# Five early weight casts on VectorE, an interleaved first norm, and column-tiled matmuls without drains

### What does this kernel compute?

```python
h = rms_norm(x, norm_g)                                  # x: (16, 2048, 1024) f32
proj = h @ w_in                                          # one combined input projection
c_val, c_gate, c_z, q, k, v, g_lr, g_r, m_conv, m_gla = split(proj)
u = c_val * sigmoid(c_gate)
u = depthwise_conv(u, conv_w, width=31, causal) + conv_b
y_conv = (silu(layer_norm(u)) * silu(c_z)) @ w_conv_out
z = g_lr @ gate_w2 + gate_b                              # rank 16
o = gated_linear_attention(q, k, v, log_sigmoid(z) / 16) # 4 heads, chunked, causal
y_gla = (rms_norm(o) * silu(g_r)) @ w_gla_out
y = sigmoid(m_conv) * y_conv + sigmoid(m_gla) * y_gla
out = rms_norm(x + y @ w_out) * final_g
```

### What does the change do?

Before the first tile, squares and evictions now alternate on ScalarE; after the third norm product VectorE casts unit 0, after the fourth it casts units 1 to 4 (before: units 0, 2 and 4 after all four products and the small constant casts on VectorE, units 1 and 3 on ScalarE after the gate). After every early cast the next load is put into the queue. The small constant casts, among them that of the gate's weights, follow on VectorE after these. The four drains of TensorE per tile are left out.

```diff
-        def cast_one(m):
+        def cast_one(m, eng=None):
             i, slot = staged.pop(m), m % NB
+            if eng is None:
+                eng = "dve" if m % 2 == 0 else "act"
...
-            elif m % 2 == 0:
+            elif eng == "dve":
...
+        def early_cast():
+            cast_one(pos["cast"], "dve")
+            pos["cast"] += 1
+            while load_one(pos["load"], 0):
+                pos["load"] += 1
...
         def gate_in(t):
             hbuf = t % 2
             bi = next_pbank()
-            S.op("pe", lambda e: e.drain())
             for kc in range(8):
...
-            S.op("pe", lambda e: e.drain())
             S.op("act", lambda e, bi=bi: e.activation(out=glr[:], in_=pb[bi][:], func=AF.Copy),
...
-            S.op("pe", lambda e: e.drain())
             for c in range(8):
                 conv_mm(t, c)
-            S.op("pe", lambda e: e.drain())
...
-        for s_ in range(4):
-            pre_sq(0, s_)
-        for s_ in range(4):
-            pre_mul(0, s_)
-            pre_pe(0, s_)
+        pre_sq(0, 0)
+        pre_sq(0, 1)
+        pre_mul(0, 0)
+        pre_mul(0, 1)
+        pre_pe(0, 0)
+        pre_sq(0, 2)
+        pre_mul(0, 2)
+        early_cast()
+        pre_pe(0, 1)
+        pre_sq(0, 3)
+        pre_mul(0, 3)
+        for _ in range(4):
+            early_cast()
+        pre_pe(0, 2)
+        pre_pe(0, 3)
```

### What does the profiler show before the change?

The page is one execution under the profiler, slowest core; times in us unless marked ns, Lnnn a source line. Parts: engine busy times, 40 slices in busy tenths (PEclk is TensorE's granted clock), DMA queues, the critical chain, the costliest instruction groups (busy, mean ns, idle before and its releaser), DMA issues.

```text
span 1533.7 us, 27762 instructions; the slowest of 8 cores (1520.6 to 1533.7 us)
## 1 busy us (share of the span) xinstructions
PE 1442.3 (94%) x8592; PEld 684.7 (45%) x8592; DVE 888.6 (58%) x1264; ACT 633.9 (41%) x1079; POOL 559.7 (36%) x664
## 2 busy tenths in 40 slices
PE   4668998999999999999999999999999999999997
PEld 2223443444544455444544444444544445444543
DVE  2258645676546765478536674376635675376633
ACT  5224844337643365423523353332534254232621
POOL 2116212434224432346224442254424352352523
PEclk9879999999999999999999999999999999999999
DMA  6997998986879779797796959697795958778561
GB/s 209 295 273 236 288 331 293 250 244 213 289 240 257 217 227 316 252 269 226 202 251 187 225 155 257 179 216 203 182 279 188 216 166 225 208 204 218 162 192 56
DMA packets 214639, 348.82 MB, mean 227 GB/s; under 512 B 67424, under 2 KB 100448, under 8 KB 214496
## 3 DMA queue, kind: packets, MB, share of 16 engines
q1 hardware_dynamic: 214352, 346.92, 79.4%
q0 software_dynamic: 144, 0.13, 0.1%
HBM read 259.81 MB, written 39.85 MB: 195 GB/s over the span
## 4 chain that ended last, share of the span: by engine, by line
PE 75%; DVE 6%; DMA 6%; SPq 5%; issue 3%; ACT 2%; POOL 1%; DVEq 0%; POOLq 0%; ACTq 0%
PE ps_pb L423 35%; PE ps_pb L433 13%; PE ps_pb L679 12%; PE ps_pb L834 7%; DMA sb_stg<-w 4%; PE ps_pb L541 4%; SPq L532 3%; DVE sb_U L547 2%; DVE sb_FP L554 1%; DMA sb_wn<-w_b 1%; SPq L378 1%; PE ps_pb L742 1%; PE ps_pb L751 1%; PE ps_pb L746 1%; DMA sb_U<-x 1%
## 5 line engine op out<-in xcount | busy, mean ns | idle before, releaser
L423 PE MATMUL ps_pb<-sb_hT,sb_wn 128*128 128x512 bf16 x2168 | 494.4, 383 | 14.7 <-DVE sb_wn L366 6.9
L423 PEld LDWEIGHTS ps_pb<-sb_hT,sb_wn 128*128 128x128 bf16 x2168 | 212.2, 99 | 268.3 <-issue 29.7
L423 PE MATMUL ps_pb<-sb_hT,sb_stg 128*128 128x512 bf16 x904 | 203.4, 379 | 1.0 <-ACT sb_yb L550 1.0
L679 PE MATMUL ps_pb<-sb_wn,sb_hT 128*128 128x512 bf16 x768 | 180.5, 392 | 23.9 <-ACT sb_wn L369 19.4
L433 PE MATMUL ps_pb<-sb_big,sb_wn 128*128 128x512 bf16 x728 | 168.9, 381 | 0.0
L978 POOL TENSOR_TENSOR sb_yb<-sb_FP 128x512 bf16<-128x512 f32 x64 | 81.1, 1267 | 181.0 <-DVE sb_FP L975 181.0
L423 PEld LDWEIGHTS ps_pb<-sb_hT,sb_stg 128*128 128x128 bf16 x904 | 87.9, 98 | 103.4 <-issue 2.4
L679 PEld LDWEIGHTS ps_pb<-sb_wn,sb_hT 128*128 128x128 bf16 x768 | 76.4, 100 | 123.9 <-issue 40.4
L556 POOL TENSOR_TENSOR sb_FP<-sb_FP,sb_yb 128x512 f32<-128x512 f32 x56 | 73.1, 1305 | 145.6 <-ACT sb_yb L550 145.6
L708 POOL TENSOR_SCALAR sb_Rbf<-sb_Tst,sb_gar 128x256 bf16<-128x256 f32 x128 | 66.7, 538 | 162.4 <-DVE sb_Tst L757 162.4
L589 POOL TENSOR_TENSOR sb_U<-sb_U,sb_FP 128x512 f32<-128x512 f32 x64 | 97.4, 1551 | 56.2 <-DVE sb_FP L575 56.2
(11 more groups left out here) (118 smaller groups left out, 2028.5 us busy)
## 6 DMA issues: line engine op xcount, KB each, us to landing
sb_wn<-w_b SPq DMA_DIRECT2D x354, 256.0 KB, 4.5
sb_stg<-w SPq DMA_DIRECT2D x152, 512.0 KB, 7.9
sb_stg<-w_b SPq DMA_DIRECT2D x198, 256.0 KB, 4.0
sb_big<-sb_u SPq DMA_DIRECT2D x256, 135.0 KB, 7.0
w_b<-sb_wn SPq DMA_DIRECT2D x88, 256.0 KB, 7.9
sb_U<-x SPq DMA_DIRECT2D x36, 512.0 KB, 7.1
out<-sb_U SPq DMA_DIRECT2D x32, 512.0 KB, 5.3
sb_xa<-x SPq DMA_DIRECT2D x28, 512.0 KB, 6.0
```

Of the source, the lines that this page charges most:

```text
L423: S.op("pe", lambda e, bi=bi, kc=kc, wap=wap: e.matmul(pb[bi][:], lhsT=wap[:, kc * 128:(kc + 1) * 128], rhs=hT[:, hbuf, kc, :], start=(kc ...
L679: S.op("pe", lambda e, bi=bi, kc=kc, s=s, wap=wap: e.matmul(pb[bi][:], lhsT=hT[:, hbuf, kc, s * 128:(s + 1) * 128], rhs=wap[:, (kc % 2) * ...
```

### What were the times without the change?

| what | before |
|---|---|
| time, median of 3 runs | 1537.07 us (1535.96 to 1540.56) |
| profiled execution, its own time | 1535.22 us |
| its span on the slowest core (core 7) | 1533.7 us |
| spans of the 8 cores | 1520.6 to 1533.7 us |
| TensorE matmul busy | 1442.3 us (94%) |
| VectorE / ScalarE / GpSimd busy | 888.6 / 633.9 / 559.7 us |
| HBM read / written by the core | 259.81 / 39.85 MB |

### Faster or slower?

New time over old: 0.9893, so faster.

| what | before | after |
|---|---|---|
| time, median of 5 runs | 1535.96 us (1534.09 to 1540.56) | 1522.06 us (1516.93 to 1525.76) |
| ratio, 95% interval | 1 | 0.9893 [0.9866, 0.9920] |
| span of the profiled execution, slowest core | 1533.7 us | 1523.5 us |
| spans of the 8 cores | 1520.6 to 1533.7 us | 1508.1 to 1523.5 us |
| TensorE matmul busy | 1442.3 us | 1441.1 us |

A forecast was written before the change was run, and what follows sets the result against it. The prediction took the kernel to be short of data in the first tile's start and TensorE-bound around the drains; 8 us from early casts plus 4 us from drains made 12 us, so 1525 us, range 1516 to 1533.

The forecast's parts named there:

- two terms: Start of the first tile, 7 to 9 us gained from early casts, counted as 8; left-out drains in all tiles, 4 us.
- the engine of the first casts: Start of first tile: with the first five casts on VectorE, units 5 to 9 and first write-backs start as staged units land.
- The size, 7 to 9 us for the casts: Start of first tile: gain counted from 9.4 us of lost transfer time between 22 and 34 us.
- the 8 us of the sum: Start of first tile: the gain of 7 to 9 us, entered as 8 in 8 + 4 = 12 us.
- Given back nearly whole.: First tile, later bound by transfers (share 1.06 from 70 to 90 us): transfer time won early should return nearly whole.
- The price, a gate some 1.5 us later: First tile's gate: its weights' cast stands behind unit 4's, so it starts some 1.5 us later; TensorE then finds unit 1 ready.
- The drains, 4 us: Around each convolution: 0.21 us idle before, 0.43 after, 0.64 x 8 tiles = 5.1 us; some may remain, so 4 us.

### Why was the prediction right?

The time was forecast at 1525 us, 12 us less than the 1537.07 us then measured, from two terms; it came to 1522.06 us, 13.9 us less than the 1535.96 us of five runs, inside the range. The main cause is the queue of weight loads: before, SyncE stood 10.9 us for ScalarE's cast of the second weight unit, which stands behind the gate's logarithm, and from 22 to 34 us 9.3 us of transfer time were lost (means of the cores). With the early casts and the new order alone, drains kept, the wait fell to 5.5 us, the lost transfer time to 0.2 us, and the kernel became 9.7 us faster (6.5 to 12.7).

- **Which part of the new start does it.** The prediction put it down to the engine of the first casts. With the order of squares and evictions alone the kernel took 0.9 us less (4.3 less to 2.6 more), so the order by itself brings nothing that can be told. With nothing but units 1 and 3 moved from ScalarE to VectorE, at their old place, it took 5.8 us less (3.2 to 8.6) on the slowest core and 7.9 us less (5.6 to 10.2) as a mean span of the cores, where casts and order together took 9.1 us less (8.0 to 10.3). So the engine of two casts carries most of this gain. Whether the place of the casts adds anything is open: the first convolution began 7.6 us earlier with the two casts moved and 10.1 us with the casts ahead as well, the order alone gives 1.3 us there, and write-backs that go out earlier may give the rest; they were not run by themselves.
- **The size, 7 to 9 us for the casts.** Measured 9.7 us by the slowest core and 9.1 us by the mean span, with intervals that hold the 8 us of the sum.
- **"Given back nearly whole."** This step says that transfer time won early comes back as time, because the tile is bound by transfers. In the first tile it held: on the slowest core the last weight load before the convolution went out 12.8 us earlier. But the lead there was larger than the transfer time won: as a mean of the cores that load landed 11.6 us earlier, of which idle transfer time makes 7.2 us (9.0 to 1.8). For the other 4.4 us the transfers themselves were shorter, which the prediction did not count (see the last section). Behind the first tile part of the lead was lost again in the profiled executions: in the whole change it is 11.9 us at the first tile's convolution and 8.4 at the third's; with the casts and drains kept 10.1 and 5.5. In that second run the matmuls of the second tile wait 2.1 us on average for reloaded weights, 0.8 before, which is 1.3 of the 3.5 us lost between the first two convolutions; other waits, none more than 0.8 us longer, and 0.7 us more of matmul time make up the rest. That a gain which was not counted and a loss which was not counted nearly cancel is luck.
- **The price, a gate some 1.5 us later.** It started at 25.50 instead of 23.94 us, 1.56 later, and cost nothing that shows: TensorE then found its weights and ran 128 matmuls without a stop.
- **The drains, 4 us.** The prediction took 0.64 us of idle time around the convolution for each of 8 tiles, 5.1 us, and let some of it stay, as a change of tile shape or a bank wait. Left out alone, the drains gave 5.5 us (2.5 to 8.8), an interval that holds the 4. None of the idle time stays around the convolution, and the period of a tile falls from 175.94 to 174.84 us, 1.10 us, which is more than the 0.64 us counted, since the low-rank gate's two drains go as well. What the sum missed the other way is that the first tiles hardly pay: with the drains left out alone, the fourth tile's convolution began when it did before (682.51 for 682.54 us, mean of the cores), and the lead grows only behind it, where tiles follow at TensorE's pace. So a gain too small for each tile was counted for too many tiles, and the product came out near; that, too, is luck.
- **The two terms add.** 9.7 + 5.5 = 15.2 us, against 13.9 us by medians and 16.4 us by the ratio for the whole change, which was measured on another occasion.

The Trainium skill, in "TensorEngine Tiling (Array Packing)", Key Properties, says: "Changing tiling mode (not just tile) drains the TensorE". If it does, these runs leave room for at most 0.1 us: without drains in the program, the matmuls ahead of the seventh tile's convolution take 7.00 us to the start of the convolution, and an equal group ahead of one of the same shape 6.91 us; with drains it was 7.29 us.

### What carries over to other kernels?

Look for a resource that goes idle early in a stage that it bounds later (here the transfers, share 0.00 for 4 us), and read from the queue's own waits which single instruction holds it; moving two casts to an engine that was free won most of what the new start gave, and the price of the whole new start, a later gate, did not show. Count a gap on the bounding engine by the period of a steady tile, and multiply it only by the tiles that follow at that engine's pace.

### What was not expected?

- TensorE's clock. Before, TensorE stopped for 6.42 us from 51.35 us, waiting for a weight cast, and its granted clock from 54 to 58 us was 0.50, the lower of its two levels (1.2 for 2.4 GHz). After, it does not stop there; it waits for weights from 58.6 us on instead, and the clock is at the same 0.50 from 66 to 70 us. So the low clock has moved, not gone. The windows view, kernel before, then two lines of the kernel after:

```profile
54.00:58.00 4.00, 0.23 (x1) 0.14 (x2) 1.07 (x2) 0.00 (x0) 0.00 (x0) 0.50 1.07 271
```

```profile
54.00:58.00 4.00, 4.00 (x21) 1.79 (x19) 1.12 (x2) 1.54 (x2) 0.54 (x1) 1.00 1.10 260
66.00:70.00 4.00, 1.01 (x2) 0.13 (x2) 3.12 (x4) 0.00 (x1) 0.74 (x2) 0.50 1.04 370
```

- The first convolution came 11.9 us earlier as a mean of the cores, more than the idle transfer time that went away. The same 24 weight loads and 18 write-backs go out up to the last load before it. Up to the landing of that load, by the busy share, the transfers are idle for 9.0 us before and 1.8 us after, and busy for 86.0 and 81.7 us, for 24.5 and 24.2 MB (means of the cores). The slowest core from its start to that landing, before, then after:

```profile
0.00:98.20 98.20, 50.83 (x210) 20.88 (x210) 33.49 (x49) 35.41 (x43) 20.21 (x39) 0.88 0.91 258
```

```profile
0.00:84.80 84.80, 48.76 (x210) 20.83 (x210) 34.12 (x51) 33.35 (x41) 19.55 (x39) 0.91 0.98 285
```

So besides idling less, the engines needed less time for nearly the same bytes. Why they did is open.
